# Expert weights as one contiguous run a partition, tokens of an expert spread over its 96 places

### What does this kernel compute?

```python
def moe_ffn(x, g_moe, w_router, router_bias, w_exp_gu, w_exp_down, w_sh_gu, w_sh_down):
    h = rmsnorm(x, g_moe).reshape(B * S, D)
    scores = jax.nn.sigmoid((h @ w_router).astype(jnp.float32))
    ...
    _, eidx = lax.top_k(jnp.where(emask, sel, NEG_INF), TOP_K)
    w = w / jnp.sum(w, axis=-1, keepdims=True) * ROUTED_SCALE
    combine = jnp.einsum('tk,tke->te', w, jax.nn.one_hot(eidx, N_EXPERTS, dtype=jnp.float32)).astype(h.dtype)
    ...
        gu = jnp.einsum('td,edf->tef', xt, w_exp_gu)
        g, u = jnp.split(gu, 2, axis=-1)
        hid = jax.nn.silu(g) * u * ct[..., None]
        return jnp.einsum('tef,efd->td', hid, w_exp_down)
    ...
    sg, su = jnp.split(h @ w_sh_gu, 2, axis=-1)
    shared = (jax.nn.silu(sg) * su) @ w_sh_down
    return x + (routed + shared).reshape(B, S, D)
```

### What was edited?

Each partition now holds consecutive rows of a weight matrix: of gate/up eight rows of 2 KB, of down two rows of 4 KB. In HBM these are one run of 16 KB and one of 8 KB. To match, the channels are dealt out in the other order too: channel d sits on partition d // 8 in place of d % 128, for the router, the shared expert's first matrix and the stored rows (h2 is written in that order), and the hidden values of the experts likewise (width index 2q + c). Second, the ramp over the places is no longer 0, 1, 2, ...: place 6q + j has rank q + 16j, so ranks 0, 1, 2, ... sit on places 0, 6, 12, ... An extra plain ramp (count_up) serves the table of overflow turns.

```diff
--- before.py
+++ after.py
@@ -42,6 +42,7 @@
 ROUTED_SCALE = 2.5
 SLOTS = 96
 TILES_MAX = -(-T // SLOTS)
+QUEUES = 16
 RING = 4
 GROUP = 8
 ARENA = 50816
@@ -193,7 +194,8 @@
         w_pg = view(8192, KD, D)
         g_ple_b = view(37504, D)
         b_ple_r = view(38528, D)
-        iota = view(49792, TILES_MAX * SLOTS)
+        slot_rank = view(49792, TILES_MAX * SLOTS)
+        count_up = view(50368, E)
         iot_i = arena[:, 41856:41856 + TILES_MAX * SLOTS].bitcast(i32)
         rank = view(43904, NT, E)
         xg = [view(at, D) for at in (39808, 40832, 46720, 47744)]
@@ -423,17 +425,17 @@
             sp.dma_start(w_o, w_out[0].rearrange("(k p) d -> p k d", p=P)).then_inc(d_wo, 16)
             sp.wait_ge(v_mT, KD)
             sp.dma_start(g_moe_b, g_moe[0].partition_broadcast(P)).then_inc(d_wr, 16)
-            sp.dma_start(w_r, w_router[0].rearrange("(k p) d -> p k d", p=P)).then_inc(d_wr, 16)
+            sp.dma_start(w_r, w_router[0].rearrange("(p k) d -> p k d", p=P)).then_inc(d_wr, 16)
             sp.dma_start(grp[:, 3, 0:E], router_bias[0].partition_broadcast(P)).then_inc(d_wr, 16)
             sp.dma_start(w_sd, w_sh_down[0].rearrange("(k p) d -> p k d", p=P)).then_inc(d_sh, 16)
 
             def load_gu(i, e=None):
                 e = i.n if e is None else e
-                sp.dma_start(w_gu[i.s4], w_exp_gu[0, bass.ds(e, 1)].rearrange("a (k p) f -> p (a k) f", p=P)).then_inc(d_gu[i.s4], 16)
+                sp.dma_start(w_gu[i.s4], w_exp_gu[0, bass.ds(e, 1)].rearrange("a (p k) f -> p (a k) f", p=P)).then_inc(d_gu[i.s4], 16)
 
             def load_dn(i, e=None):
                 e = i.n if e is None else e
-                sp.dma_start(w_dn[i.s4], w_exp_down[0, bass.ds(e, 1)].rearrange("a (k p) f -> p (a k) f", p=P)).then_inc(d_dn[i.s4], 16)
+                sp.dma_start(w_dn[i.s4], w_exp_down[0, bass.ds(e, 1)].rearrange("a (p k) f -> p (a k) f", p=P)).then_inc(d_dn[i.s4], 16)
 
             def store_rows(t):
                 sp.wait_ge(v_h2, t + 1)
@@ -441,7 +443,7 @@
             for t in range(NT - 1):
                 store_rows(t)
             sp.wait_ge(pe_wo, NT)
-            sp.dma_start(w_sg, w_sh_gu[0].rearrange("(k p) d -> p k d", p=P)).then_inc(d_sh, 16)
+            sp.dma_start(w_sg, w_sh_gu[0].rearrange("(p k) d -> p k d", p=P)).then_inc(d_sh, 16)
             load_gu(item(0, 0))
             store_rows(NT - 1)
             load_gu(item(0, 1))
@@ -596,11 +598,13 @@
                 pool.memset(iv[:, 5, a], float(TOPK * P * a))
             pool.memset(iv[:, 3], -NO_ROW)
             pool.memset(iv[:, 7], -NO_ROW).then_inc(p_info, 1)
-            link(pool.iota(iot_i[:], pattern=[[1, TILES_MAX * SLOTS]], base=0, channel_multiplier=0))
+            link(pool.iota(iot_i[:], pattern=[[SLOTS, TILES_MAX], [1, QUEUES], [QUEUES, SLOTS // QUEUES]], base=0, channel_multiplier=0))
             pool.memset(xg[0], 0.0)
             pool.memset(xg[1], 0.0)
             pool.wait_ge(v_sh, 1)
-            pool.tensor_copy(iota, iot_i[:]).then_inc(p_iota, 1)
+            link(pool.tensor_copy(slot_rank, iot_i[:]))
+            link(pool.iota(iot_i[:, 0:E], pattern=[[1, E]], base=0, channel_multiplier=0))
+            pool.tensor_copy(count_up, iot_i[:, 0:E]).then_inc(p_iota, 1)
 
             last_h, last_y = pool.to_reg(T - 1), pool.to_reg(T * TOPK - 1)
 
@@ -853,7 +857,8 @@
                 act.wait_ge(pe_gu, i.n + 1)
                 if not (isinstance(i.n, int) and i.n < 2):
                     act.wait_ge(pe_hidT, i.n - i.lag2 + 1)
-                act.activation(hid[0:SLOTS, i.s2], bank[2 + i.s2][0:SLOTS, 0:FF], ACT.Silu).then_inc(a_sg, 1)
+                act.activation(hid[0:SLOTS, i.s2].rearrange("s (c q) -> s c q", q=P), bank[2 + i.s2][0:SLOTS, 0:FF].rearrange("s (q c) -> s c q", q=P),
+                               ACT.Silu).then_inc(a_sg, 1)
 
             def hidT_upper(i):
 
@@ -1155,7 +1160,8 @@
                 if t >= 2:
                     dve.wait_ge(pe_h2T, 2 * (t - 2) + 2)
                     dve.wait_ge(d_h2[t % 2], 16)
-                dve.scalar_tensor_tensor(h2[:, t % 2], x_sb[:, t], rs[:, t:t + 1], g_moe_b, ALU.mult, ALU.mult).then_inc(v_h2, 1)
+                dve.scalar_tensor_tensor(h2[:, t % 2].rearrange("p (k q) -> p q k", q=P), x_sb[:, t].rearrange("p (q k) -> p q k", k=KD),
+                                         rs[:, t:t + 1], g_moe_b.rearrange("p (q k) -> p q k", k=KD), ALU.mult, ALU.mult).then_inc(v_h2, 1)
 
             def h2T_tile(t):
                 dve.wait_ge(pe_h2T, 2 * t + 2)
@@ -1248,7 +1254,7 @@
                 for k in range(1, TILES_MAX):
                     link(dve.tensor_scalar(more[:, 4:5], start, float(k - 1), None, ALU.add))
                     link(dve.tensor_scalar(more[:, 5:6], extra, float(k), None, ALU.is_ge))
-                    link(dve.tensor_scalar(hot[k - 1], iota[0:E, 0:E], more[:, 4:5], more[:, 5:6], ALU.is_equal, ALU.mult))
+                    link(dve.tensor_scalar(hot[k - 1], count_up[0:E], more[:, 4:5], more[:, 5:6], ALU.is_equal, ALU.mult))
                 for k in range(1, TILES_MAX):
                     link(dve.memset(val[:, k:k + 1], float(k * SLOTS)))
                 dve.tensor_copy(val[:, 0:1], tcol[0:E, 0:1]).then_inc(v_hot, 1)
@@ -1266,7 +1272,7 @@
                     dve.wait_ge(pe_info, i.n - i.lag2 + 1)
                 dve.tensor_copy(info_t[:, i.s2], info[:, bass.ds(e, 1)].rearrange("p e a c -> p (e a c)"))
                 dve.tensor_tensor(
-                    onehot[:, i.s2], iota[:, bass.ds(k, SLOTS)].unsqueeze(1).broadcast_to([P, NT, SLOTS]),
+                    onehot[:, i.s2], slot_rank[:, bass.ds(k, SLOTS)].unsqueeze(1).broadcast_to([P, NT, SLOTS]),
                     rank[:, :, bass.ds(e, 1)].broadcast_to([P, NT, SLOTS]), ALU.is_equal).then_inc(v_oh, 1)
 
             def index(i):
@@ -1303,7 +1309,8 @@
             def hidden(i):
 
                 dve.wait_ge(a_sg, i.n + 1)
-                dve.tensor_tensor(hid[0:SLOTS, i.s2], bank[2 + i.s2][0:SLOTS, FF:2 * FF], hid[0:SLOTS, i.s2], ALU.mult).then_inc(v_hid, 1)
+                rows_of = hid[0:SLOTS, i.s2].rearrange("s (c q) -> s c q", q=P)
+                dve.tensor_tensor(rows_of, bank[2 + i.s2][0:SLOTS, FF:2 * FF].rearrange("s (q c) -> s c q", q=P), rows_of, ALU.mult).then_inc(v_hid, 1)
 
             def hidT_lower(i):
 
```

### What did one profiled run look like?

How to read it: one execution, slowest core, us unless ns; L and a number is a source line. 1 busy time by engine, 2 the same in 40 slices (tenths; PEclk the granted TensorE clock), 3 DMA queues, 4 the chain that set the end, 5 groups by cost and what they waited for, 6 DMA issues and landing times.

```text
span 1344.5 us, 16956 instructions
## 1 busy us (share of the span) xinstructions
PE 1225.9 (91%) x5546; PEld 811.9 (60%) x5546; DVE 861.9 (64%) x1274; ACT 667.8 (50%) x1049; POOL 289.6 (22%) x279
## 2 busy tenths in 40 slices
PE   6999998899999999889999999998999899899188
PEld 3444456677774487456666666666666566666166
DVE  2101159455553525688887878777888788787685
ACT  3111143154442112156876776677777677677321
POOL 1000049800000004133222322222222222222010
PEclk9899999899998999988998999999999999999689
DMA  9400113030003027648999999999999999998781
GB/s 355 152 1 0 32 63 94 1 126 1 1 0 125 0 88 261 231 158 291 360 342 346 352 346 343 349 345 345 352 353 352 337 344 346 351 356 298 300 353 48
DMA packets 121836, 299.06 MB, mean 222 GB/s; under 512 B 11301, under 2 KB 20281, under 8 KB 119738
## 3 DMA queue, kind: packets, MB, share of 16 engines
q1 hardware_dynamic: 105538, 261.67, 54.7%
q0 software_dynamic: 14336, 33.58, 7.4%
q10 hardware_dynamic: 1912, 3.15, 0.7%
HBM read 283.68 MB, written 31.46 MB: 234 GB/s over the span
## 4 chain that ended last, share of the span: by engine, by line
PE 61%; DMA 20%; DVE 5%; ACT 4%; SPq 3%; issue 3%; POOL 3%; ACTq 0%; DVEq 0%; POOLq 0%
DMA arena<-in_w_exp_gu 20%; PE bank L1760 9%; PE bank L1463 6%; PE bank L1619 4%; PE bank L1733 4%; PE bank L1830 4%; PE bank L1734 3%; PE bank L1735 3%; PE bank L1590 3%; PE bank L1643 3%; SPq L436 3%; PE bank L1499 2%; PE bank L1669 2%; PE bank L1560 2%; PE bank L1565 2%
## 5 line engine op out<-in xcount | busy, mean ns | idle before, releaser
L1295 DVE TENSOR_TENSOR gu_lo<-arena,gu_hi 128x2048 fp32r<-128x2048 f32 (+1 forms) x128 | 259.1, 2025 | 97.2 <-ACT gu_hi L842 97.1
L842 ACT ACTIVATE gu_hi<-arena 128x1024 fp32r<-128x1024 f32 (+1 forms) x192 | 225.8, 1202 | 101.5 <-DMA arena<-in_w_exp_gu 69.3
L626 POOL DMA_INDIRECT y_rows<-arena,idx x64 | 99.7, 1558 | 475.3 <-ACT arena L872 439.1
L1733 PE MATMUL bank<-gu_hi,xT_hi 128*96 128x512 f32 x448 | 181.9, 406 | 5.2 <-DVE xT_lo L1287 4.4
L1734 PE MATMUL bank<-gu_lo,xT_hi 128*96 128x512 f32 x448 | 178.6, 399 | 0.0
L1735 PE MATMUL bank<-gu_hi,xT_lo 128*96 128x512 f32 x448 | 177.9, 397 | 0.0
L1301 DVE TENSOR_TENSOR w_lo<-arena,w_hi 128x2048 fp32r<-128x2048 f32 x64 | 146.5, 2289 | 7.1 <-ACT w_hi L849 5.8
L849 ACT ACTIVATE w_hi<-arena 128x2048 fp32r<-128x2048 f32 x64 | 122.2, 1910 | 0.0
L1760 PE MATMUL bank<-w_hi,hid_hi 128*96 128x512 f32 x256 | 86.6, 421 | 36.6 <-ACT arena L872 36.6
L524 POOL TENSOR_SCALAR rtmp<-ssum 128x1 f32<-128x1 f32 x20 | 7.3, 367 | 408.2 <-ACT arena L816 250.6
L1733 PEld LDWEIGHTS bank<-gu_hi,xT_hi 128*96 128x96 f32 x448 | 73.6, 164 | 33.5 <-issue 5.5
(11 more groups left out here) (300 smaller groups left out, 2072.7 us busy)
## 6 DMA issues: line engine op xcount, KB each, us to landing
arena<-in_w_exp_gu SPq DMA_DIRECT2D x64, 2048.0 KB, 20.8
arena<-in_w_exp_down SPq DMA_DIRECT2D x64, 1024.0 KB, 17.7
arena<-y_rows SPq DMA_DIRECT2D x16, 1024.0 KB, 7.5
arena<-in_w_in SPq DMA_DIRECT2D x8, 1024.0 KB, 5.2
arena<-in_w_in SPq DMA_DIRECT2D x8, 720.0 KB, 20.8
arena<-in_w_out SPq DMA_DIRECT2D x1, 4096.0 KB, 13.2
arena<-in_w_ple_gate SPq DMA_DIRECT2D x1, 4096.0 KB, 14.5
arena<-in_x SPq DMA_DIRECT2D x4, 512.0 KB, 12.1
```

The lines of the kernel that those rows point to most:

```text
L626: pool.indirect_dma_start(y_rows, bass.IndirectOffsetOnAxis(idx[:, i.s8, 1:2], 0), y_sb[0:SLOTS, i.s2], None, bounds_check=last_y, oob_is_ ...
L842: act.activation(gu_hi[h][:, k0 - base:k1 - base], w_gu[i.s4][:, k0:k1], ACT.Copy).then_inc(a_guhi, 1)
L1295: dve.tensor_tensor(gu_lo[i.s4][piece], w_gu[i.s4][:, k0:k1], gu_hi[piece].bitcast(f32), ALU.subtract).then_inc(v_gulo, 1)
L1733: mm(out_gu, xT_hi[:, k], upper, start=k == 0, stop=False)
```

### How fast was the old version?

| | before |
|---|---|
| median of 3 runs (lowest to highest) | 1344.14 us (1343.06 to 1348.84) |
| the profiled execution: its time / its span | 1346.3 us / 1344.5 us |
| PE busy / DVE / ACT / GpSimd (POOL) | 1225.9 / 861.9 / 667.8 / 289.6 us |
| DMA packets and bytes | 121836, 299.06 MB |
| load of one expert's gate and up weights, 2048 KB, issue to landing | 20.8 us (median of 64) |
| load of one expert's down weights, 1024 KB | 17.7 us (median of 64) |
| gather of an expert's rows / scatter of its results | 8.4 / 7.5 us (median of 64) |

### What was expected?

The prediction took weight transfers to bound the expert loop, with PE's pace just below. From 1344 us it took 45 us for the loop and added 4 us of extra work: 1303 us, range 1286 to 1335.

### Faster or slower?

New time over old: 0.9668, so faster.

| | median us (lowest to highest) | ratio to before, 95% interval |
|---|---|---|
| before, beside the change | 1346.43 (1343.06 to 1348.84) | |
| after | 1299.26 (1294.32 to 1311.06) | 0.9668 (0.9635 to 0.9701) |

A forecast was written before the change was run, and what follows sets the result against it.

The forecast's parts named there:

- PE's own pace: Expert loop, 720 to 1220 us: 510 instructions per 100 us against 461, so 1.106 times as fast if transfers kept up.
- the whole gain of 45 us: Expert loop: longer weight pieces make it PE-bound, 500 us become 452, 48 us less, of which 45 are kept.
- add little: Spread places: they even out gathers and scatters over the transfer engines, a small part of the bytes; no size given.
- the DMA share of 0.99: Expert loop, 720 to 1220 us: DMA share 0.99 at 347 GB/s while PE idles 34 us.
- the comparison with 427 GB/s: Near the end, 8 KB pieces move 427 GB/s against 347 in the loop; that stretch only reads.
- the 384 that the prediction counted on: Expert loop: 384 GB/s, 347 x 1.106, needed to reach PE's pace; expected to get there, or close.
- The rival of the prediction: Expert loop: mixed gathers and scatters set 347 GB/s, only additions stay, 1347 us or 1355; chance of slower 0.06.
- The additions: Added work outside and inside the loop: strided normalised rows, second ramp and copy, strided hidden product; 4 us in the sum.
- the normalised rows read with a stride of eight: Four instructions of 1.28 us each take twice that, one or two on the path: 1 to 3 us.
- the second ramp and its copy on GpSimd: Before the index work, GpSimd makes a second ramp and copy: 1 to 2 us.
- The strided hidden product: Inside the expert loop: under a microsecond an expert, and off the bound engine.

### Why was the prediction right in its time and wrong in its cause?

**The main cause.** Spreading an expert's tokens over its 96 places gave most of the gain, because it evened out what the gathers and scatters put on the 16 DMA engines. With that part alone the kernel took 1312.11 us, 34 of the 47 us of the whole change (ratio 0.9747, interval 0.9727 to 0.9766). With the long weight runs alone it took 1339.13 us, 7 us less than before (ratio 0.9952, interval 0.9934 to 0.9969).

**How it works.** A gather or scatter of 96 rows is dealt to the 16 DMA engines in groups of six consecutive places. An expert has 64 tokens on average (512 x 8 / 64). Filled from the first place on, they make ten full groups and leave five engines without a row, twice an expert. Two runs show that it is the groups: with the tokens over all 96 places but filling every other group of six first, so that again ten groups of an average expert are full and five empty, the kernel was back at 1341.66 us (ratio to before 0.9982, interval 0.9955 to 1.0010); and with the places spread a gather of 72 rows had 16 row packets under way at a time where it had 12 before, and took 1512 ns from its first packet to its last where it took 2083 ns. The pace alone would also allow some other uneven use of neighbouring partitions; that the groups of six are worked off side by side, each by itself, is what the count of packets shows. The Trainium skill, "DMA: Bandwidth & Descriptors", section "Why a DMA increments its semaphore by 16 and not by 1", says that a copy is split over the largest number of engines up to 16 that divides the slowest dimension of both its sides, and names 96 partitions as a case of 16. By that rule six partitions fall to each, and the 12 packets under way for 72 rows agree.

**The size.** For an expert with the average of 64 tokens, an estimate of what the fullest engine carries goes as follows. Each engine carries 3 MB / 16 = 196.6 KB of an expert's weights. A full group adds six rows of 4 KB gathered and six scattered, 49.2 KB, which makes 245.8 KB; an even share adds four and four, which makes 229.4 KB, 6.7% less. The pace can be taken from the starts of the gate/up loads between 720 and 1180 us:

```
kernel                         us an expert    KB on the fullest engine    KB per us
before                         10.59           245.8                       23.2
places alone                   10.02           229.4                       22.9
even groups of six first       10.64           245.8                       23.1
long runs alone                10.48           245.8                       23.5
both (after)                    9.57           229.4                       24.0
before, half the down bytes     9.57           213.0                       22.3
```

The first three use the same pieces and agree within 1.3%, while their loads differ by 7%: the pace of the loop follows the load of the fullest engine. The last two are PE's own pace, so their KB per us is only what was asked for. With the spread, 0.57 us an expert over some 60 experts is the 34 us.

**The step that failed.** The prediction said that longer pieces would raise the transfers' rate and so bring the whole gain of 45 us; they brought 7 us alone. Of the spread places it said that they "add little", since gathers and scatters are "a small part of the bytes"; they brought 34 us alone. Against the total those bytes are small: 0.52 of 3.67 MB. What counts is what they add to the fullest engine, 49.2 KB against an even 32.8. The prediction also read the DMA share of 0.99 as transfers at their limit, and the limit as a matter of piece size. That share is an average, and 0.99 was no ceiling: with the places spread it was 1.04 with the same pieces, with half of the down bytes left out it was still 0.95, and it was 0.99 after the change, where nothing waited for weights any more.

**The other wrong reading** was the comparison with 427 GB/s in the stretch of 8 KB pieces near the end. The prediction did say that this stretch only reads, but then gave pieces all the gain. An 8 KB piece took 323 ns in that stretch (1255 to 1275 us), and one of down weights in the loop took 364 ns with the long runs alone. There the loop moved 351 GB/s, against 347 before and the 384 that the prediction counted on, and long gate/up runs alone, with the places filled from the first on, took 1344.20 us (ratio 0.9988, interval 0.9964 to 1.0012), no gain.

**What held.** The loop was bound by transfers and PE's own pace was the floor. The kernel before with half of the down weights left out took 1291.95 us, with PE busy in all of 460 us of the loop. The estimate of that pace, 510 PE instructions per 100 us read from the loop's start, came out at 511. The profiled execution of the whole change reached this floor, with PE busy in all of 460 us and 9.57 us an expert; the median is 5 us above it. So the forecast time (1303 us) was near the measured 1299.26 us, whatever brought it there: the limit was read rightly, and that the change came to it was luck as far as its cause goes. With the wrong cause, the same prediction would have put the spread alone at no gain and the runs alone at 45 us; both would have missed widely.

**The rival of the prediction**, that the loop's rate came from mixing gathers and scatters with the weight reads and so the kernel would be slower, was nearer to the cause: the gathers and scatters did hold the rate down. But the slower end did not come, because the spread places, the other part of the same change, took that hold away.

**Where the rest of the 47 us comes from.** After the spread alone the loop was still above PE's pace, 10.02 against 9.57 us an expert, and ScalarE still waited 44 us for gate/up weights. With the long runs as well, that gap closed in the profiled execution, and PE's pace ends the gain: 13 us more by the medians, about 11 us by the ratios (0.9747 to 0.9668). Alone the runs gave 7 us. The intervals are too wide to say that the runs give more behind the spread than without it. Which of the two weight matrices brings the rest stays open: with spread places and only gate/up in long runs the four executions reached from 1292.12 to 1312.79 us.

**The additions** were put at 4 us, and nothing of that size shows. The prediction had the normalised rows read with a stride of eight; in the kernel they are read in order and written 128 elements apart. That write took 2.07 us in place of 1.28, and the second ramp and its copy on GpSimd took 0.18 and 0.24 us, yet the first gather, which comes behind both, was issued at 559.37 us against 559.28 us. That is no exact price: in the kernel that loads half of the down weights, which is the same as before up to there, it was issued at 556.99 us. The strided hidden product took 0.414 us as before.

### What carries over to other kernels?

When a transfer is dealt to the DMA engines by place and some places are skipped, count the bytes on the fullest engine, with all that it carries in that time, rather than the total: this loop went at about 23 KB per us of that engine wherever transfers bound it. A mean DMA share near 1 says neither that the transfers bound the loop nor that the engines are evenly loaded; ask who waits for a landing, and how the share and GB/s move when the load is dealt otherwise. When two parts of a change both press on the same bound, run each part alone: a right total proves neither.

### What did the runs show of the hardware?

- Strides cost unequally: VectorE's multiply of 128x1024 float32 that writes SBUF 128 elements apart took 2.07 us against 1.28 us, while ScalarE's Silu (96x256) and VectorE's product of it, which read PSUM two elements apart, kept their 0.38 and 0.41 us.
- Longer pieces took a little less time for their bytes. From 720 to 1180 us the 2 KB pieces took 92 ns on average before, eight of them 736 ns; a 16 KB piece took 694 ns with the long runs alone and 632 ns after the whole change. A 4 KB piece of down took 191 ns before, two of them 382 ns; an 8 KB piece took 364 ns with the runs alone and 378 ns after. The kernel gained 0.5% from the runs alone.
- A place that an indirect DMA skips still shows as a packet of 4 bytes: the gather of 55 rows has 57 such packets, 41 for the skipped places and 16 more. From 720 to 1180 us of the kernel before, the 4-byte packets of the gathers and scatters took 9 ns on average.
- With the places alone changed four executions lay within 2.5 us, while the four of the whole change spread over 17 us. The runs do not show why.
